# Two transformer-like blocks on one core: expert results added to the output by accumulating scatters, with new joints, opening and mask

## The diff under test

1. **Second experts.** `residual_norm` stores x4 straight into the output. Slot weights are computed on PE at the start of `pairs_to_output` (`weigh_block`, two times 16 products), copied per pair by POOL (`name_weights`), and the result rows are scaled when they leave PSUM. Each pair's scatter goes to the rows of its tokens in the output with `compute_op=ALU.add`, and waits until the scatter before it has landed. A pair is now experts e and e + 32, so that no token occurs twice in one scatter. y2, x4's load, the gathers, the adds and the stores at the end are gone. `name_beyond` moves from `route` into this block.
2. **Clearing.** `diff_attention` clears only y1, 32 MB less.
3. **Joints.** `end_stage` becomes `retire`: no barrier; GpSimd clears the retired semaphores in a later block. The gate stores of the recurrent branch are awaited at the end of `rnn_o` instead of at its front, and the first two parts of `w_rnn_o` are loaded ahead into space of `wa` (`EarlyParts`). Its first items run k outermost. `keep_running` goes from 15 to 5 and from 14 to 6.
4. **Opening.** x is loaded ahead of the slab. The lanes hold four blocks of 512 columns instead of four k-blocks, so no sum over lanes is needed; one bank is copied and turned by four transposes. The gate rows are made in four lanes of 128. The first slab of the in-projection's weights (2 MB) is loaded during the opening (`FirstParts`).
5. **Mask.** One `tensor_tensor_reduce` over all keys adds the mask and takes the maximum.

```diff
 def scatter(half, par):
     n = half * 2 + par
     for z in range(2):
         pool.wait_ge(y_copied[z], n + 2)
-    nc.gpsimd.tensor_copy(rows_to[par][:], rt.row_to[:, bass.ds(n, 1)]).then_inc(places_named, 1)
+    nc.gpsimd.tensor_copy(rows_to[par][:], rt.row_from[:, bass.ds(n, 1)]).then_inc(places_named, 1)
+    name_weights(n + 2, par)
     pool.wait_ge(places_named, n + 1)
+    if par == 1:
+        pool.wait_ge(stored[0], half * 16 + 16)
+    elif not (isinstance(half, int) and half == 0):
+        pool.wait_ge(stored[1], half * 16)
-    pool.indirect_dma_start(out=y_rows, out_offset=..., in_=y[:, par], ...)
+    pool.indirect_dma_start(out=out, out_offset=..., in_=y[:, par], ..., bounds_check=T - 1,
+                            compute_op=ALU.add).then_inc(stored[par], 16)
...
-self.views = [w.rearrange("(m e) (p k) n -> m p e (k n)", p=P, e=2) for w in (w_gate, w_up, w_down)]
+self.views = [w.rearrange("(e m) (p k) n -> m p e (k n)", p=P, e=2) for w in (w_gate, w_up, w_down)]
...
-nc.scalar.copy(y[:, par, 0:BANK], ps_y[:, 0:BANK]).then_inc(y_copied[0], 1)
+act.wait_ge(weights_named, n + 1)
+nc.scalar.activation(y[:, par, 0:BANK], ps_y[:, 0:BANK], ACT.Identity, scale=by[par][:, 0:1]) \
+    .then_inc(y_copied[0], 1)
-nc.vector.tensor_copy(y[:, par, BANK:], ps_y[:, BANK:]).then_inc(y_copied[1], 1)
+dve.wait_ge(weights_named, n + 1)
+nc.vector.tensor_scalar(y[:, par, BANK:], ps_y[:, BANK:], by[par][:, 0:1], None, ALU.mult).then_inc(y_copied[1], 1)
...
-for i in range(TT):
-    for z in range(2):
-        pool.indirect_dma_start(out=y_row(i, z), out_offset=None, in_=y_rows, ...).then_inc(y_in[z][i], 16)
-for i in range(TT):
-    store(i)
-nc.vector.scalar_tensor_tensor(out_row(i), y_row(i, z), rt.weight[:, i, z:z + 1], rest, ALU.mult, ALU.add)
...
+ch.link(V.tensor_copy(w_high[:], w))
+ch.link(V.tensor_tensor(w_low[:], w, w_high[:], ALU.subtract))
+weigh_block(w_high)
+name_beyond(V, ch, rt, choice, hots.cnt, y[0:1].rearrange(...), bef[:])
+ch.settle()
+dve.wait_ge(slots_weighed, 1)
+weigh_block(w_low)
+dve.wait_ge(slots_weighed, 2)
+V.tensor_copy(rt.slot_weight[:], ps_w[:, 0:rt.NB]).then_inc(weight_taken, 1)
...
-    def end_stage(self):
-        self.nc.clear_and_free_semaphores(self.stage_sems)
-        self.stage_sems, self.next_sems = self.next_sems, []
-        self.nc.all_engine_barrier()
+    def retire(self):
+        self.retired += self.stage_sems
+        self.stage_sems, self.next_sems = self.next_sems, []
+    def clear_retired(self):
+        if self.retired:
+            self.nc.clear_and_free_semaphores(self.retired)
+            self.retired = []
...
-keep_running(core, ps[:, 0, 0:P], 15)
+keep_running(core, ps[:, 0, 0:P], 5)
...
-                    keep_running(core, ps[:, 0, 0:P], 14)
+                    keep_running(core, ps[:, 0, 0:P], 6)
...
-for b in range(2):
-    act.wait_ge(x_stored[b], 16 * (KD // 2))
-    act.wait_ge(y_stored[b], 16 * (KD // 2))
+next_parts.unseen = [(x, 16 * (KD // 2)) for x in x_stored + y_stored]
...
+sp.wait_ge(gates_done, KD)
+next_parts.load(sp, wa[:])
...
+for i, (x_rows, _, _) in enumerate(tiles):
+    sp.dma_start(xt[:, i], x_rows).then_inc(x_loaded[i], 16)
 for k in range(KD):
     sp.dma_start(slab[:, k], w[:, k, 0:RUN]).then_inc(w_loaded[k], 16)
-for i, (rows, _, _) in enumerate(tiles):
-    sp.dma_start(xt[:, i], rows).then_inc(x_loaded[i], 16)
...
+for k in range(KD):
+    pe.wait_ge(w_loaded[k], 16)
+    for l in range(LANES):
+        last = nc.tensor.matmul(ps_r[lane(l), :], cs[:, k], slab[:, k, l * BANK:(l + 1) * BANK],
+                                start=(k == 0), stop=(k == KD - 1))
+    last.then_inc(streamed, 1)
+pe.wait_ge(sums_copied, 1)
+for j in range(BANK // P):
+    last = nc.tensor.transpose(ps_c[:, j * P:(j + 1) * P], sums[:, j * P:(j + 1) * P], core.ident[:])
...
+sp.wait_ge(u_used, 2)
+first_slab.load(sp)
...
-diag = ps[:, n % 2, qt * P:(qt + 1) * P]
-ch.link(V.tensor_tensor(diag, diag, bar[:], ALU.add))
-ch.link(V.reduce_max(st[:, b, 0:1], ps[:, n % 2, 0:(qt + 1) * P], AX_X))
+scores = ps[:, n % 2, 0:(qt + 1) * P]
+of_keys = bar[:, TT - 1 - qt:TT].rearrange("p t k -> p (t k)")
+ch.link(V.tensor_tensor_reduce(scores, scores, of_keys, 1.0, -3.0e38, ALU.add, ALU.max, st[:, b, 0:1]))
```

More of the change, by code:

```diff
@@ L178, in opening @@
         ps_r = ctx.enter_context(nc.psum_tensor("open_ps_r", [P, BANK], F32))
-        unit = lambda u: slab[:, u].rearrange("p (l n) -> p l n", l=LANES)
-        row = lambda c: xt[0:1, c // 2, row_cols(c)]
+        unit = lambda u: slab[:, u].rearrange("p (k n) -> p k n", k=LANES)
+        lane = lambda l: slice(l * LANE, (l + 1) * LANE)
+        sums_of = lambda c: (ps_m, ps_r)[c % 2]
+        first_rows = lambda tile, c: tile[0:P:LANE, c]
+        first_slab.place(slab[:, 0:2].rearrange("p u n -> p (u n)"))
         cs = core.cond
@@ L245, in turn_rows_of, with turn_x @@
                         .then_inc(v_turned, 1)
[L247 to L282, removed]
+                def turn_x(i):
                     pe.wait_ge(xn_ready, i + 1)
@@ L323, in _ @@
                         root(i - 1)
[L324 to L327, removed]
                 root(n - 1)
+                act.wait_ge(streamed, KD)
+                nc.scalar.copy(sums[:], ps_r[:]).then_inc(sums_copied, 1)
                 def op(dst, src, scale, shift):
@@ L369, in _ @@
                 for i in range(n):
[L370 to L373, removed]
                     normalise(i)
@@ L461, in feature_major, with __init__, load, linear @@
     return rows.rearrange("p (k q) -> p q k", k=kd)
-def linear(core, name, h, kc, tokens, w, out, features_first, n_slabs, tail=0, S=512):
+class EarlyParts:
+    def __init__(self, core, name, w, kc, S):
+        self.chunk, self.S = kc // 4, S
+        self.rows = w.rearrange("(k p) n -> p k n", p=P)
+        self.loaded = [core.sem_over_end(f"{name}_w_loaded{b}") for b in range(2)]
+        self.raw, self.unseen = None, []
+    def load(self, sp, raw):
+        self.raw = raw.rearrange("p k n -> p (k n)").rearrange("p (i k n) -> p i k n", i=2, k=self.chunk)
+        for i in range(2):
+            sp.dma_start(self.raw[:, i], self.rows[:, i * self.chunk:(i + 1) * self.chunk, 0:self.S]).then_inc(self.loaded[i], 16)
+def linear(core, name, h, kc, tokens, w, out, features_first, n_slabs, tail=0, S=512, early=None):
     nc = core.nc
@@ L481, in linear @@
     h_split = core.sem(f"{name}_h_split")
-    w_loaded = [core.sem(f"{name}_w_loaded{b}") for b in range(2)]
+    w_loaded = early.loaded if early else [core.sem(f"{name}_w_loaded{b}") for b in range(2)]
     w_high = core.sem(f"{name}_w_high")
@@ L506, in load, with _ @@
                             .then_inc(w_loaded[i % 2], 16)
-                with sp.Fori(0, turns) as it:
+                if early:
                     for b in range(2):
-                        load(it * 2 + b, S)
+                        load(b, S)
+                    with sp.Fori(0, turns - 1) as it:
+                        for b in range(2):
+                            load(it * 2 + (2 + b), S)
+                else:
+                    with sp.Fori(0, turns) as it:
+                        for b in range(2):
+                            load(it * 2 + b, S)
                 if tail:
                     load(n_slabs, tail)
+            @block.gpsimd
+            def _(pool):
+                core.clear_retired()
             @block.tensor
@@ L642, in _ @@
                     dve.wait_ge(w_high, i + 1)
-                    low_part(nc, low[:, 0, part, 0:S], raw[:, i % 2, :, 0:S], high[:, 0, part, 0:S]).then_inc(w_split, 1)
+                    low_part(nc, low[:, 0, part, 0:S], first_raw(i), high[:, 0, part, 0:S]).then_inc(w_split, 1)
                     if split_h:
@@ L2759, in pairs_to_output @@
         rows_to = [sb(f"rows_to{b}", [P, 1], I32) for b in range(2)]
+        by = [sb(f"by{b}", [P, 1]) for b in range(2)]
+        w_high, w_low = sb("w_high", [P, 2 * TT], F32R), sb("w_low", [P, 2 * TT])
+        bef = sb("bef", [1, rt.over])
+        NE, hot_s, hot_b = hots.NE, hots.slot, hots.block
         x = weights.x
@@ L2846, in _ @@
                 gather(0, 1)
-                with pool.Fori(0, E // 2 - 1) as it:
-                    gather(it + 1, 0)
-                    scatter(it, 0)
-                    gather(it + 1, 1)
-                    scatter(it, 1)
+                pool.wait_ge(weight_taken, 1)
+                for b in range(2):
+                    name_weights(b, b)
+                gather(1, 0)
+                scatter(0, 0)
+                gather(1, 1)
+                scatter(0, 1)
+                with pool.Fori(0, E // 2 - 2) as it:
+                    gather(it + 2, 0)
+                    scatter(it + 1, 0)
+                    gather(it + 2, 1)
+                    scatter(it + 1, 1)
                 scatter(E // 2 - 1, 0)
@@ L2949, in down @@
                     last.then_inc(y_done, 1)
+                for part in range(2):
```

(5 more changed lines are left out.)

338 lines of the change are left out of this document (193 added, 145 removed).

## The program it belongs to

```python
h = x                                              # second_block
u = rmsnorm(h, norm1_g)
x_r, y_r, c_q, c_kv, k_pe, g_a, g_b = split(u @ w_in)
h_r = rg_lru(causal_depthwise_conv(x_r), ...)
branch_a = (h_r * gelu(y_r)) @ w_rnn_o
branch_b = mla_attention(c_q, c_kv, k_pe, ...)
h = h + (sigmoid(g_a) * branch_a + sigmoid(g_b) * branch_b) @ w_out
v = rmsnorm(h, norm2_g)
for token, (expert, weight) in two_chosen(v):      # top group, then top 2 of its 8
    h[token] += weight * (silu(v[token] @ w1[expert]) * (v[token] @ w3[expert])) @ w2[expert]
return h
```

## The kernel as it stood

| | |
|---|---|
| median of 3 runs | 3273.21 us (3271.75 to 3282.59) |
| the profiled execution | 3278.94 us, span 3276.8 us |
| mean granted clock of TensorE | 0.949 |
| PE busy | 2915.8 us, 89% of the span |
| DVE, ACT, POOL busy | 1279.0, 816.6, 306.9 us |
| DMA moved | 694.49 MB, mean 212 GB/s |

### Profiler output for the unedited kernel

One profiled execution on the slowest core, in us unless ns is written; L12 is line 12 of the kernel. 1 busy time (PEld: TensorE's weight loads), 2 busy tenths in 40 slices (PEclk: granted clock), 3 DMA queues, 4 the chain that ended last, 5 costly groups with the idle time before them and its releaser, 6 DMA issues. The chain is left out here.

```text
span 3276.8 us, 42600 instructions
## 1 busy us (share of the span) xinstructions
PE 2915.8 (89%) x17186; PEld 1849.8 (56%) x17186; DVE 1279.0 (39%) x2472; ACT 816.6 (25%) x1395; POOL 306.9 (9%) x441
## 2 busy tenths in 40 slices
PE   5999989987989999997999998888999987877773
PEld 3788757756863333335877887544767873332231
DVE  5321168766651111116465212355674552111113
ACT  5220145544210000003355212233343210100000
POOL 0210000001010000002000000131001101111113
PEclk8999989978999999998999999999999998999887
DMA  7222199051469999998211212200004439999997
GB/s 280 60 81 71 54 365 400 5 180 45 158 253 374 411 411 414 408 404 284 93 39 52 89 66 93 80 15 7 1 1 174 165 141 407 420 420 421 417 415 306
DMA packets 204885, 694.49 MB, mean 212 GB/s; under 512 B 32003, under 2 KB 80054, under 8 KB 154790
## 3 DMA queue, kind: packets, MB, share of 16 engines
q1 hardware_dynamic: 164662, 587.48, 46.1%
q0 software_dynamic: 27520, 75.53, 6.1%
q10 hardware_dynamic: 12528, 29.01, 2.3%
HBM read 579.03 MB, written 138.07 MB: 219 GB/s over the span
## 5 line engine op out<-in xcount | busy, mean ns | idle before, releaser
L2915 PE MATMUL exp_ps_g<-exp_gu,exp_xT 128*64 128x512 f32 x992 | 253.4, 669 | 87.5 <-DMA exp_gu<-in_exp_w 81.3
L2553 PE MATMUL exp_ps_g<-exp_raw,exp_xT 128*32 128x512 f32 x2256 | 313.8, 593 | 0.0
L2915 PEld LDWEIGHTS exp_ps_g<-exp_gu,exp_xT 128*64 128x64 f32 x992 | 83.7, 154 | 237.5 <-issue 204.4
L737 PE MATMUL inproj_ps<-inproj_w_low,h1T_high 128*128 128x512 f32 (+1 forms) x448 | 177.9, 397 | 1.1 <-DVE inproj_w_low L441 1.1
L2553 PEld LDWEIGHTS exp_ps_g<-exp_raw,exp_xT 128*32 128x32 f32 x2256 | 87.3, 110 | 160.2 <-issue 160.2
L739 PE MATMUL inproj_ps<-inproj_w_high,h1T_high 128*128 128x512 f32 (+1 forms) x448 | 174.9, 390 | 0.0
L738 PE MATMUL inproj_ps<-inproj_w_high,h1T_low 128*128 128x512 f32 (+1 forms) x448 | 174.3, 389 | 0.0
L2553 PE MATMUL exp_ps_g<-exp_lent,exp_xT 128*32 128x512 f32 x816 | 168.4, 593 | 0.0
L2576 PE MATMUL exp_ps_y<-exp_raw,exp_hT 128*32 128x512 f32 x1152 | 158.8, 592 | 1.4 <-DVE exp_hT L2679 1.4
L2672 DVE TENSOR_TENSOR exp_h<-exp_sg,exp_ps_g 128x512 f32<-128x512 f32 x24 | 26.2, 1092 | 325.3 <-ACT exp_sg L2634 325.3
L3080 DVE TENSOR_TENSOR exp_h<-exp_sg,exp_ps_g 128x256 f32<-128x256 f32 x32 | 19.6, 612 | 334.8 <-ACT exp_sg L3009 334.8
(11 more groups left out here) (588 smaller groups left out, 6092.3 us busy)
## 6 DMA issues: line engine op xcount, KB each, us to landing
exp_gu<-in_exp_w SPq DMA_DIRECT2D x62, 2048.0 KB, 29.0
exp_dn<-in_exp_w SPq DMA_DIRECT2D x32, 2048.0 KB, 26.5
exp_raw<-in_expert_w_down SPq DMA_DIRECT2D x48, 1024.0 KB, 17.6
exp_raw<-in_expert_w_gate SPq DMA_DIRECT2D x47, 1024.0 KB, 16.3
exp_raw<-in_expert_w_up SPq DMA_DIRECT2D x47, 1024.0 KB, 15.9
scratch_y<-da_zero SPq DMA_DIRECT2D x1, 32768.0 KB, 149.2
scratch_y<-da_zero SPq DMA_DIRECT2D x1, 24576.0 KB, 67.6
exp_lent<-in_expert_w_gate SPq DMA_DIRECT2D x17, 1024.0 KB, 18.2
```

What stands on the lines that cost most here:

```text
L737: nc.tensor.matmul(dst, a_h, b_l, start=(k == 0), stop=False)
L2553: last = nc.tensor.matmul(ps_g[lane, z], xT[:, n % 2, k, lane], weights.ring(of_lane[l])[:, j * F:(j + 1) * F], start=(k == 0), stop=(k == ...
L2915: last = nc.tensor.matmul(ps_g[side(e)], xT[:, m.par, k, side(e)], gu[:, m.buf, :, e, k, :], start=(k == 0), stop=(k == KD - 1))
```

## On the chip

Run time went down by 1.0%.

| | median us | runs | ratio to before |
|---|---|---|---|
| before | 3275.65 | 4, from 3271.75 to 3282.59 | |
| changed | 3242.0 | 4, from 3239.73 to 3246.0 | 0.9896 (0.9875 to 0.9917) |

The changed kernel is 1.0% faster, 33.7 us; 3231 was forecast, with a range of 3205 to 3258. Of the rivals it is A's number, and only just: 3242.0 lies on the border between A's own range (3218 to 3242) and C's (3242 to 3258). (The chances of A, B and C add up to 0.83, where the forecast says 80%.) The profiled execution took 3239.73 us (span 3238.0), 2.3 under its median.

The account below looks back on a forecast made before the run. The full DMA weight stream bounds the second experts, PE most else, with a bare tail. Savings of 62.1 less 20 for accumulates take 3278.94 to 3236.8; less 5.7 gives 3231 us, own range 3218 to 3242, 80% within 3205 to 3258.

Parts of the forecast that it names:

- A: The forecast itself, additions in the scatters costing +20 us: 3231, own range 3218 to 3242, chance 0.48.
- C: Rival: an accumulating scatter takes three times a plain one's engine time, +40 us: 3251 (3242 to 3258), chance 0.15.
- B: Rival: accumulating scatters cost no more than plain ones, 62 us saved: 3211 (3205 to 3218), chance 0.20.
- The tail: End of kernel: result gathers, adds, x4's load and stores go, only the last scatter's landing remains: −37 us (−34 to −39).
- The recurrent joint: Recurrent branch to rnn_o: no wait for gate stores, weights already loaded: −9 us (−6 to −12).
- The opening: Start of kernel: earlier first evacuation (−4) and a shorter tile loop (about −4): −8 us (−5 to −11).
- The GLA joint: GLA to out-projection: ordinary joint −1.4, fewer fill-ins −2.5, slower clock +0.7: −3.2 us (−2 to −5).
- The waits: Second experts: each scatter awaiting the previous landing costs nothing while an accumulate lands within 15.7 us.
- The pairs 32 apart: Expert weight transfers: two blocks 32 MB apart instead of 1 MB, same bytes and run length: 0 us.
- The accumulate: +20: Second experts: an addition costs one more 0.69 us of all engines, 29 scatters under full queues: +20 us (0 to +40).
- the dip, −1.5: Weight stream at 2748 to 2750, share 0.47: route ending 3.8 us earlier fills it, −1.5 us (0 to −2).
- MLA, −2: MLA mask: one instruction replaces 64 additions and the maximum, mostly cover because DVE idles 59.0 us: −2 us (−6 to +3).

Follow-up runs that it names:

- before_add: The kernel before with its 32 scatters adding onto the pair's own scratch rows instead of overwriting, no wait added: 3304.37 us, ratio 1.0087.
- after_no_add: The changed kernel with its 32 scatters overwriting output rows instead of adding, same waits: 3215.29 us, ratio 0.9813 to before.

## Looking back

### Why the forecast came out as it did

Ten profiles, five of the kernel before and its neighbours and five of the changed one and its neighbours, give each stretch with its scatter. The times are from the first or to the last real product of a stage.

| stretch | five of before, us | five of changed, us | difference | forecast |
|---|---|---|---|---|
| start to first in-projection product | 84.6 (84.1 to 85.3) | 74.6 (72.6 to 76.2) | −10.0 | −8 |
| diff_attention scores | 217.6 (216.0 to 220.6) | 219.1 (217.4 to 219.6) | +1.5 | 0 |
| their end to the out-projection's first product | 175.6 (171.1 to 178.4) | 172.7 (170.7 to 174.4) | −2.9 | −3.9 |
| out-projection | 108.8 | 110.1 | +1.3 | +0.7 |
| last recurrent product to first of rnn_o | 15.1 (14.8 to 15.5) | 5.9 (5.8 to 5.9) | −9.3 | −9 |
| MLA scores | 216.5 (215.1 to 218.4) | 211.6 (four with the fused mask) | −4.9 | −2 |
| out2's last product to the weight stream | 11.7 | 10.6 | −1.0 | −1.35 |
| stream to PE's last product | 542.1 (three without additions, or with half rows) | 572.4 (four with additions) | +30.3 | +18.5 |

**Right.** The tail: −37 forecast, 44.4 − 7.8 = −36.6 in the traces. The recurrent joint, −9. The opening, −8 forecast, −10.0 over five and −8.4 in the profiled pair; the first evacuation was forecast at 40.8 and came at 42.81, the tile loop after it gained more than was allowed. The GLA joint with its slow start: −4.2 in the profiled pair from DVE's end to the first real product (forecast −3.9); over five profiles the −2.9 of the table lies inside the scatter. That product takes 0.77 us at a granted clock of 0.55, against 0.48 us before, and the out-projection is 1.3 us longer (forecast +0.7), so that part of the time gained is given back. The clearing of y2, 0. The waits, 0. The pairs 32 apart, 0; the Trainium skill (page "DMA: Bandwidth & Descriptors", section "Latency and other measured facts") speaks of the pitch between partitions, which here stays at 8 KB, and no run here gave these transfers a larger one.

**The step that failed: "The accumulate: +20".** The mechanism was the forecast's, an added row costs its DMA engine a second row's time, and it measured 327 against 159 ns. The Trainium skill's rule (page "Collectives: The Full Stack", section "The bandwidth ceiling"), two source reads for an addition and half the rate, agrees with this: the ratio is 2.06. The size of the term was wrong: 28.2 us in before_add and 26.7 in after_no_add, not 20. The count of engine time was right as far as it goes. From the start of the stream until the 185th of its 192 MB (of 2^20 bytes) has landed, summed over the single packets of the traces, those of q0 take 58.8 us of all 16 engines in before_add and 40.7 in before: +18.1; until the last 8 KB packet of weights it is 62.9 against 42.9: +20.0, the forecast's number. But up to the first mark the stretch grew by 21.3, since the packets of q1 took 1.7 us more and 1.5 us are in neither sum (in the changed kernel, against before, 24.3 us: 18.2, 3.0 and 3.1); and by PE's last product it has grown by 26.2, so that 5 us more come after the mark. Some 1.7 of these are PE's last full product, 8.79 us at a granted clock of 0.81 in before_add and 7.09 us at 1.00 in before. Why the weights' packets take longer, and why the last 7 MB do, stays open.

**The step beside it: the dip, −1.5.** The share dip of 0.47 in the earlier trace rows is gone (1.03 at 2716 to 2718, the corresponding place), but the stretch from the stream's start to PE's last product did not get shorter. Without additions it is 542.1 in three kernels and 545.5 in after_no_add, with additions 569.0 in before_add and its neighbour and 572.4 in four kernels: both times 3.4 us longer in the changed kernels. Until the 185th MB after_no_add is 0.8 us ahead of before, so that there the time is lost after it; 1.7 us of it is again PE's last full product (8.78 us at a clock of 0.81), and the rest stays open. The row of +30.3 is thus 27 for the additions and 3.4 that no run here explains.

**MLA, −2, was mis-sized the other way.** The forecast took DVE's idle time of 59.0 us as cover. The waits above show that DVE is idle before a unit and late in it: what is idle time in the sum is a step on the path in each unit. The feared price, twice the pace for two operands, was not there.

**Terms and time.** The forecast saved 42.1 us and 33.7 came, 8.4 less; the other 2.4 of the 11 us by which 3242.0 lies above 3231 are the starting point (3273.21 on record, 3275.65 beside the changed kernel). The terms account for the 8.4: the additions cost 7 to 8 us more than forecast and the stream 5 more, while the opening gave 2 and the mask 3 more. That misses of both signs cancel in part is luck. So is the profiled pair, where the sum was forecast as 3236.8 and came out at 3239.73: its gains before the experts are 30.8 us and are 23.5 as a mean of the five against the five, one of them with the old mask (23.6 forecast). In the pair, stretches in which the change does little or nothing happened to be shorter: the one from the diff_attention scores to the out-projection by 7.7 us, the one from rnn_o to the MLA scores by 3.9 (0.1 in the mean of the five).

**What each part was worth.** The tail's 36.6 us less the 30.3 by which the stream grew leave 6; the opening 8 to 10, the recurrent joint 9, the mask 5 to 6, and the other joints 2 to 3 make up the rest. The largest edit gave less than the opening. No run was a version that beats the changed kernel: after_no_add leaves out the sum itself.

### What to carry to other kernels

Price a transfer that adds like two that copy, in the engines' time, wherever the queues are full, and take that as a lower bound: here 18 to 20 us by packets became 26.7 to 28.2 in all, for reasons that are in part open. For a chain of waits only its landing time matters, and that grew by 1.5 us here. Idle time of an engine is cover only if it lies after its step; where the same engine stands between two others in each round, its instruction is on the path. A few microseconds in a single profile are not a gain: over five profiles, the same stretch differed by up to 7 us.

### What the runs showed that was not expected

A fused addition and maximum over 1024 columns in PSUM takes 1229 ns, the plain maximum 1225, and the readout of the result 142 more. An indirect scatter that adds takes POOL 1.6 us to issue instead of 1.0, for rows of 2 KB as of 4 KB. Removing 32 MB of writes from a stage with a DMA share of 1.02 left PE's busy time at 47.64 of 50 us, the same as before.
